# A mixture-of-experts block in fp32 pairs: all low parts of the mixer's weights on VectorE, and another order of the splits

### What is the reference?

```python
h = rms_norm(x, norm_mix_g)
q, k, v, u, g = split(h @ w_in)                   # w_in is 1024 x 4096
attn = moba_attention(q, k, v, rel_bias)          # 8 heads of 64, causal, one block of 256 keys
pooled = (causal_multiscale_pool(u) @ pool_w per group) * pool_scale
gates = sigmoid(g.reshape(b, s, 2, d))
merged = gates[:, :, 0] * (attn @ w_o_attn) + gates[:, :, 1] * (pooled @ w_o_pool)
x = x + merged @ w_out
hf = rms_norm(x, norm_ffn_g)
x = x + moe_ffn(hf, ...)                          # w_gate_up 32 x 1024 x 2048, w_down 32 x 1024 x 1024
x = x + sigmoid(rms_norm(x, norm_ple_g) @ w_ple_gate) * (p @ w_ple_proj)
return rms_norm(x, norm_final_g)
```

### What does the change do?

GpSimd makes no low parts any more: VectorE makes all of them, in the order in which ScalarE makes the high parts. The high parts of w_o units 0, 3 and 1 are made during the w_in products, and that of w_o unit 2 after the evacuations of the turned probabilities. On VectorE the low parts of w_o units 0 and 3 come during w_in, and those of units 1 and 2 after those evacuations. The low part of w_out unit 0 stands ahead of the w_o products' evacuations, and those of units 2 and 3 behind the merge. The waits of TensorE ask for the same units as before.

```diff
--- before.py
+++ after.py
@@ -40,8 +40,9 @@
     + [(1, 12), (2, 11), (3, 7), (4, 8)]
 U_O, U_OUT = N_IN, N_IN + 4
 
-LO_ON_POOL = (U_O, U_O + 2, U_O + 3, U_OUT + 2, U_OUT + 3)
-LO_ON_DVE = [u for u in range(UNSPLIT, U_OUT + 4) if u not in LO_ON_POOL]
+
+HI_ORDER = tuple(range(UNSPLIT, 13)) + (U_O, 13, 14, 15, U_O + 3, U_O + 1, U_O + 2) + tuple(range(U_OUT, U_OUT + 4))
+LO_ORDER = HI_ORDER
 
 C_MIX, C_FFN, C_PLE, C_POOL, C_RW, C_BGU = 0, 8, 16, 24, 28, 28 + KD * E
 N_PACK = C_BGU + E * 16
@@ -191,7 +192,7 @@
         h_ready = [sem(f"h_ready{i}") for i in range(2)]
         h_hi_ready, h_lo_ready = sem("h_hi_ready"), sem("h_lo_ready")
         unit_used, hi_ready, lo_ready = sem("w_in_unit_used"), sem("weight_hi_ready"), sem("weight_lo_ready")
-        part_hi, pool_lo_ready = sem("merged_hi_ready"), sem("weight_lo_ready_from_pool")
+        part_hi = sem("merged_hi_ready")
         merged_full = sem("merged_full")
         v_out = sem("v_evacuated")
         bias_mm, bias_copied = sem("bias_mm"), sem("bias_copied")
@@ -246,14 +247,8 @@
             else:
                 eng.wait_ge(s_wout[(u - U_OUT) // 2], 32)
 
-        def split_in(u):
-            return u - UNSPLIT + 1
-
         def wait_lo(eng, u):
-            if u in LO_ON_POOL:
-                eng.wait_ge(pool_lo_ready, LO_ON_POOL.index(u) + 1)
-            else:
-                eng.wait_ge(lo_ready, LO_ON_DVE.index(u) + 1)
+            eng.wait_ge(lo_ready, LO_ORDER.index(u) + 1)
 
         def hi_of(u):
             return ring_split[PLACES[u][1]][:, :]
@@ -428,10 +423,6 @@
                 last = pool.tensor_tensor(pooled[:, j, :], pooled[:, j, :], u_t[:, j, :], ALU.subtract)
                 src = dst
             last.then_inc(pooled_ready, 1)
-            for u in LO_ON_POOL:
-                pool.wait_ge(hi_ready, split_in(u))
-                pool.tensor_tensor(lo_of(u), ring[:, PLACES[u][0], :], hi_of(u).bitcast(F32),
-                                   ALU.subtract).then_inc(pool_lo_ready, 1)
 
         @block.scalar
         def _(act):
@@ -485,16 +476,16 @@
                 g2 = g_t[:, 2 * i:2 * i + 2, :].rearrange("p c t -> p (c t)")
                 act.activation(g2, g2, ACT.Sigmoid).then_inc(g_out, 1)
             hi(10)
-            for i in range(5):
+            for i, units in enumerate(((11,), (12, U_O), (13,), (14, 15, U_O + 3), (U_O + 1,))):
                 g_sigmoid(i)
-                hi(11 + i)
+                for u in units:
+                    hi(u)
 
             for block, prob in enumerate((prob1, prob0)):
                 act.wait_ge(max_ready, block + 1)
                 for h in range(HEADS):
                     act.activation(prob[:, h, :], prob[:, h, :], ACT.Exp, bias=stat(40 + 8 * block + h),
                                    accum_out=stat(56 + 8 * block + h)).then_inc(exp_done, 1)
-            hi(U_O)
 
             for i in range(2):
                 act.wait_ge(pooled_done, i + 1)
@@ -508,7 +499,7 @@
                 act.wait_ge(probt_done, i + 1)
                 act.activation(prob_t[:, 4 * i:4 * i + 4, :].rearrange("p j q -> p (j q)"), bank(i),
                                ACT.Copy).then_inc(probt_out, 1)
-            hi(U_O + 1)
+            hi(U_O + 2)
             for i in range(5, 8):
                 g_sigmoid(i)
             act.wait_ge(probt_done, 6)
@@ -516,7 +507,7 @@
                 act.wait_ge(pv_done, i + 1)
                 act.activation(attn_hi[:, 2 * i:2 * i + 2, :].rearrange("p c t -> p (c t)"), bank(6 + i),
                                ACT.Copy).then_inc(attn_hi_out, 1)
-            for u in range(U_O + 2, U_OUT + 4):
+            for u in range(U_OUT, U_OUT + 4):
                 hi(u)
 
             for jj in range(4):
@@ -1003,7 +994,7 @@
             tt(h_lo, h_t, h_hi.bitcast(F32), ALU.subtract).then_inc(h_lo_ready, 1)
 
             def lo(u):
-                dve.wait_ge(hi_ready, split_in(u))
+                dve.wait_ge(hi_ready, HI_ORDER.index(u) + 1)
                 tt(lo_of(u), ring[:, PLACES[u][0], :], hi_of(u).bitcast(F32), ALU.subtract).then_inc(lo_ready, 1)
             dve.wait_ge(rms_sqrt, 1)
             dve.reciprocal(row256[:, :], row256[:, :]).then_inc(row_ready, 1)
@@ -1056,12 +1047,20 @@
 
             for i in range(8):
                 scale_g(i)
-                if i < 5:
-                    lo(11 + i)
+                if i == 0:
+                    lo(11)
+                if i == 1:
+                    lo(12)
+                    lo(U_O)
                 if i == 2:
+                    lo(13)
                     masked_scores(0, prob1, ps[:, 0:4 * BANK], bias)
                 if i == 3:
+                    lo(14)
+                    lo(15)
+                if i == 4:
                     maxima(0, prob1)
+                    lo(U_O + 3)
                 if i == 5:
                     masked_scores(1, prob0, ps[:, 4 * BANK:6 * BANK], bias[:, :, P:T])
                     maxima(1, prob0)
@@ -1083,18 +1082,18 @@
                 dve.tensor_copy(prob_t[:, 4 * i:4 * i + 4, :].rearrange("p j q -> p (j q)"),
                                 bank(i)).then_inc(probt_out, 1)
             lo(U_O + 1)
+            lo(U_O + 2)
             for i in range(2):
                 dve.wait_ge(attn_hi_out, i + 1)
                 tt(attn_lo[:, 2 * i:2 * i + 2, :].rearrange("p c t -> p (c t)"), bank(6 + i),
                    attn_hi[:, 2 * i:2 * i + 2, :].rearrange("p c t -> p (c t)").bitcast(F32),
                    ALU.subtract).then_inc(attn_out, 1)
+            lo(U_OUT)
             dve.wait_ge(g_out, 8)
             for jj in range(4):
                 dve.wait_ge(po_done, jj + 1)
                 m = mid[:, jj * BANK:(jj + 1) * BANK]
                 chain(tt(m, bank(jj), g_t[:, 8 + 2 * jj:10 + 2 * jj, :].rearrange("p c t -> p (c t)"), ALU.mult))
-                if jj == 0:
-                    lo(U_OUT)
             lo(U_OUT + 1)
             for jj in range(4):
                 dve.wait_ge(ao_done, jj + 1)
@@ -1107,6 +1106,8 @@
                 tt(merged_lo[:, 2 * jj:2 * jj + 2, :].rearrange("p c t -> p (c t)"), m,
                    merged_hi[:, 2 * jj:2 * jj + 2, :].rearrange("p c t -> p (c t)").bitcast(F32),
                    ALU.subtract).then_inc(merged_ready, 1)
+            lo(U_OUT + 2)
+            lo(U_OUT + 3)
             dve.wait_ge(s_x, 16)
 
             def turned_evac(n, b, col, view, first=0, chunks=KD):
```

### What did one profiled run look like?

The page is one execution under the profiler, slowest core; times in us unless marked ns, Lnnn a source line. Parts: engine busy times, 40 slices in busy tenths (PEclk is TensorE's granted clock), DMA queues, the critical chain, the costliest instruction groups (busy, mean ns, idle before and its releaser), DMA issues.

```text
span 1162.0 us, 13678 instructions
## 1 busy us (share of the span) xinstructions
PE 1062.6 (91%) x5354; PEld 476.6 (41%) x5354; DVE 357.8 (31%) x603; ACT 203.6 (18%) x312; POOL 48.1 (4%) x39
## 2 busy tenths in 40 slices
PE   7998888999999999999999999999999999999987
PEld 6998873333333333333333333333333333333333
DVE  5547655222232222222222222222222222222313
ACT  4345612111111100111111110111111111111124
POOL 1321510000000000000000000000000000000000
PEclk9999998999999999999999999999999999999989
DMA  8665577999999999999999999999999999999910
GB/s 313 237 259 226 208 301 309 396 428 429 428 430 428 430 428 429 428 429 428 429 429 428 429 428 430 428 430 428 429 428 429 428 428 429 429 428 428 419 47 36
DMA packets 38135, 440.91 MB, mean 379 GB/s; under 512 B 4384, under 2 KB 7328, under 8 KB 8672
## 3 DMA queue, kind: packets, MB, share of 16 engines
q1 hardware_dynamic: 37536, 438.86, 90.0%
q10 hardware_dynamic: 576, 1.72, 0.4%
HBM read 437.95 MB, written 2.62 MB: 379 GB/s over the span
## 4 chain that ended last, share of the span: by engine, by line
DMA 51%; PE 43%; DVE 3%; ACT 1%; POOL 1%; issue 1%; SPq 0%; DVEq 0%; ACTq 0%
DMA ring<-in_w_down 50%; PE ps L653 41%; POOL ring_split L433 1%; PE ps L893 1%; DVE mid_split L1107 1%; DMA ring<-in_w_in 1%; DVE mid L1104 0%; PE ps L850 0%; DVE ring L1054 0%; PE ps L782 0%; PE ps L749 0%; ACT ring_split L464 0%; PE ps L857 0%; ACT hfn_split L524 0%; DVE xg L1102 0%
## 5 line engine op out<-in xcount | busy, mean ns | idle before, releaser
L653 PE MATMUL ps<-ring,xg 128*64 128x512 f32 x2048 | 446.5, 594 | 0.9 <-DVE xg L1185 0.9
L653 PE MATMUL ps<-ring,mid 128*64 128x512 f32 (+1 forms) x1088 | 262.1, 599 | 61.8 <-DMA ring<-in_w_down 60.5
L653 PEld LDWEIGHTS ps<-ring,xg 128*64 128x64 f32 x2048 | 144.2, 137 | 298.7 <-issue 297.6
L1185 DVE TENSOR_TENSOR xg<-ps,consts 128x512 f32<-128x512 f32 x32 | 22.1, 692 | 654.8 <-PE ps L850 654.8
L653 PEld LDWEIGHTS ps<-ring,mid 128*64 128x64 f32 (+1 forms) x1088 | 81.4, 140 | 220.1 <-issue 131.3
L570 ACT ACTIVATE gu_sb<-ps 128x1024 f32<-128x1024 f32 x32 | 32.7, 1023 | 446.8 <-PE ps L653 446.8
L1215 DVE TENSOR_TENSOR acc<-acc,ps 128x1024 f32<-128x1024 f32 x66 | 77.4, 1214 | 12.1 <-PE ps L653 12.1
L653 PE MATMUL ps<-acc_split,ring_split 128*128 128x256 f32 x384 | 69.8, 283 | 0.0
L580 ACT ACTIVATE y_sb<-ps 128x512 f32<-128x512 f32 x32 | 19.1, 597 | 272.9 <-PE ps L653 272.9
L653 PE MATMUL ps<-y_sb,sel 64*128 64x512 f32 x256 | 63.6, 615 | 0.7 <-ACT y_sb L580 0.7
L653 PE MATMUL ps<-hfn,pick 128*64 128x512 f32 x256 | 62.2, 607 | 0.8 <-DVE pick L1172 0.8
(11 more groups left out here) (167 smaller groups left out, 633.6 us busy)
## 6 DMA issues: line engine op xcount, KB each, us to landing
ring<-in_w_gate_up SPq DMA_DIRECT2D x120, 2048.0 KB, 24.7
ring<-in_w_down SPq DMA_DIRECT2D x62, 2048.0 KB, 25.5
ring<-in_w_gate_up SPq DMA_DIRECT2D x16, 1024.0 KB, 7.5
ring<-in_w_in SPq DMA_DIRECT2D x15, 1024.0 KB, 5.4
ring<-in_w_out SPq DMA_DIRECT2D x4, 1024.0 KB, 4.8
ring<-in_w_down SPq DMA_DIRECT2D x4, 1024.0 KB, 10.1
ring<-in_w_ple_gate SPq DMA_DIRECT2D x4, 1024.0 KB, 9.1
ring<-in_w_o_pool SPq DMA_DIRECT2D x2, 1024.0 KB, 7.3
```

What stands on the lines that cost most here:

```text
L653: return pe.matmul(o, l, r, start=start, stop=stop, **kw)
L1185: tt(xg[:, h, :, :].rearrange("p (a c) s -> p a c s", a=2), bank(6).rearrange("p (c a s) -> p a c s", c=4, a=2), consts[:, C_FFN:C_FFN + K ...
```

### How fast was the old version?

| | |
|---|---|
| median of 3 runs | 1165.28 us (1164.43 to 1166.08) |
| the profiled execution's own time | 1163.76 us |
| its span in the profile | 1162.0 us |
| TensorE busy | 1062.6 us, 91% |
| VectorE busy | 357.8 us, 31% |
| ScalarE busy | 203.6 us, 18% |
| GpSimd busy | 48.1 us, 4% |
| chain that ended last | DMA 51%, TensorE 43%, VectorE 3%, GpSimd 1% |

### What happened to the run time?

| | before | after |
|---|---|---|
| median of 4 runs each | 1164.86 us (1163.93 to 1166.08) | 1152.15 us (1151.07 to 1152.60) |
| the profiled execution's own time | 1163.76 us | 1152.45 us |
| its span | 1162.0 us | 1150.7 us |
| GpSimd busy | 48.1 us | 21.8 us |
| VectorE busy | 357.8 us | 356.6 us |

The account below looks back on a forecast made before the run. The experts' weight transfers, at 428 GB/s, were taken to set the end, starting earlier as the mixer shortens. Savings of 3 + 3.3 + 4.9 = 11.2 us gave 1154.3 us, between 1150.5 and 1159.5.

Parts of the forecast that it names:

- The three savings that were named: In the mixer: softmax's last product keeps 3 us, TensorE's w_o product waits 3.3 us, the merge 4.9 us; sum 11.2 us.
- The softmax's last product: On VectorE beside a GpSimd subtraction: 5.25 us to about 1.2 us, 4 us less, of which 3 us kept.
- The delay of w_in: Split of w_o unit 0 waits for a late weight, pushing the gates' scaling back about 2 us; part reaches TensorE.
- The w_o products: TensorE's attention-branch products no longer wait 2.97 us for GpSimd; with the small wait before the first product, 3.3 us.
- The merge: Low part and the add before it: about 6 us go, 4.9 us kept behind ScalarE's and VectorE's w_out work.
- The way to the end: From mixer to end: a shorter mixer starts the experts' weight stream earlier, and the end moves by the same amount.

### Why was the prediction right, and which of its terms were off?

The prediction said 1154.3 us (1150.5 to 1159.5), 11.2 us faster; measured were 1152.15 us, 12.7 us faster. The main cause is that GpSimd makes no low parts any more. With all of them on VectorE and the high parts in the old order the kernel took 1151.2 us against 1165.9 us, so the engine gives the whole gain without w_o's early splits. With the new order and GpSimd on its five units it took 1158.1 us. The two overlap, and the order adds nothing that was measured on top of the engine.

The three savings that were named are the ones that the traces show. That the total is only 1.5 us from the forecast is in part luck: one term was too good by 1 us and one that saves 2.5 us was missing. (1154.3 and 11.2 us also start from 1165.5 us, 0.2 us above the median that was known.)

1. **The softmax's last product.** It was expected to lose 4 us and keep 3 of them, as w_in would end about 1 us later. It lost 4.03 us (5.25 to 1.22 us), but w_in ended 2.05 us later: ScalarE waited until 79.0 us for the first w_o unit to land, VectorE's scaling of the gates slid with it, and TensorE stood still from 97.6 to 99.2 us. Net 2.0 us. The delay of w_in was named in the forecast and taken at half its size.

2. **TensorE's clock behind the stall.** This term was missing, and is the largest error. While VectorE's product was held up, TensorE was idle for 4.3 us and the granted clock fell to 0.50 (1.2 GHz), so that the 24 transposes of the probabilities took 5.38 us. After the change the clock stays at 1.00 (2.4 GHz) and they take 2.84 us: 2.5 of the 2.9 us by which the pool branch's products gained further. With one w_o unit alone moved off GpSimd the clock stays at 1.00 there and the transposes take 2.84 us too; the same holds with nothing moved and GpSimd's subtractions cut into eighths, where the product took 1.47 us. So the low clock goes with the stall and not with GpSimd being at work. The kernel with the one unit moved is 6.1 us faster (1159.8 us), but its time proves less than its transposes, as TensorE's waits and clock changed further on as well.

3. **The w_o products.** Forecast 3.3 us: TensorE's wait of 2.97 us for GpSimd ahead of the attention branch's products goes, and one of 0.3 us ahead of the pool branch's. Both waits are gone. Between the two branches 3.20 us were gained, and the 0.3 us came ahead of them. That step held.

4. **The merge.** Forecast 4.9 us, measured 4.65 us. Its first add and first low part lose 3.16 + 4.27 - 2 x 0.69 = 6.1 us, and part goes to ScalarE's three high parts and VectorE's w_out unit 1, which stand ahead, as was said. In the changed kernel GpSimd would cost more here than in the kernel before: with the low parts of w_out units 2 and 3 alone put back on it the kernel took 1160.0 us, 7.9 us more than the changed one. Its first subtraction then begins 0.4 us ahead of the merge, and both operations wait one out (4.40 and 4.19 us).

5. **The way to the end.** The gain was to pass in full to the end. In the traces it does not: the merge ended 12.74 us earlier, but the profiled spans differ by 11.3 us. 1.6 us are lost on the way, as the second expert's products ran at the lower clock for some 3 us (0.50 from 203 to 205 us) and took 20.92 us instead of 19.27 us. That the medians differ by 12.7 us, like the merge, does not show the step right: the profiled execution of before is 1.1 us faster than its kernel's median. Of 20 further runs of the kernel before, the nine with a mean granted clock of 0.989 or 0.990 took 1163.05 to 1164.93 us; of the eleven with 0.986 to 0.988 ten took 1165.13 to 1168.00 us. So the runs that set its median probably had a lower clock somewhere too; no trace shows where.

Two windows of the changed kernel there (busy PE, PEld, DVE, ACT, POOL, then the granted clock, DMA share and GB/s):

```profile
203.00:204.00 1.00, 1.00 (x4) 0.24 (x2) 1.00 (x2) 0.00 (x0) 0.00 (x0) 0.50 0.99 426
204.00:205.00 1.00, 1.00 (x4) 0.24 (x2) 1.00 (x2) 0.00 (x0) 0.00 (x0) 0.50 0.95 410
```

Why the clock falls there is open. Seven kernels were profiled, one execution each. The kernel before and the one with the new order and GpSimd kept (1158.1 us) have 19.27 us there, the other five 20.91 to 20.96 us. It may be what set 1158.1 us apart from the 1160.0 us with only w_out units 2 and 3 on GpSimd, as both have the same slow merge. That is not shown.

**How GpSimd slows VectorE.** It does not take a share of a rate; VectorE waits for its instruction to end. Before the change the softmax's product ended at 115.07 us, 1.1 us after GpSimd's subtraction (109.48 + 4.50 = 113.98), which is about the product's own time. With each subtraction cut into eight pieces and nothing moved, the three slow operations, this product and the merge's first add and low part, fell from 5.25, 3.16 and 4.27 us to 1.47, 1.15 and 1.08 us.

It goes both ways: GpSimd's instruction waits for VectorE's as well. In the kernel before, first two operations of VectorE, then two of GpSimd (start, duration):

```profile
131.54 3.16 DVE L1007 TENSOR_TENSOR ring_split<-ring,ring_split 128x2048 fp32r<-128x2048 f32 x1 [3.08 <-ACT ring_split L464]
...
143.14 3.16 DVE L1104 TENSOR_TENSOR mid<-mid,xg 128x512 f32<-128x512 f32 x1
```

```profile
132.51 6.61 POOL L433 TENSOR_TENSOR ring_split<-ring,ring_split 128x2048 fp32r<-128x2048 f32 x1
...
145.71 5.07 POOL L433 TENSOR_TENSOR ring_split<-ring,ring_split 128x2048 fp32r<-128x2048 f32 x1
```

VectorE's low part at 131.54 us ends at 134.70 us and the subtraction of 6.61 us beside it 4.42 us later, at 139.12 us; the add ends at 146.30 us and the subtraction of 5.07 us 4.48 us later. Each of the two took its usual 4.5 us behind VectorE's instruction. TensorE's wait of 2.97 us was for the one of 6.61 us, so about 2.1 us of it (6.61 - 4.50) came from VectorE holding up GpSimd. The operation of the merge that reads PSUM took 0.68 to 0.69 us in each of the five traces in which GpSimd ran beside it; the slowed ones above read two operands from SBUF (the tiles other than `ps`). The Trainium skill, SBUF — State Buffer, "Who interferes with whom", states that the port pair which VectorE shares with GpSimd is an exclusive lock, that a VectorE instruction with two SBUF inputs contends with a GpSimd instruction that reads SBUF, and that one with at most one SBUF input, outside the 2-port modes, does not; the order of issue decides who blocks. The durations above agree. One operation with a single tensor operand was slow too: with the new order and GpSimd kept, a scaling of 128x8 numbers took 1.68 us instead of 0.17 us and ended with GpSimd's subtraction (102.99 against 102.95 us). Why is not shown.

GpSimd is also slow itself: a subtraction that waited for nothing took 4.50 us where VectorE took 2.29 us. Cut into eighths it was slower still, TensorE waited 7.0 us, and of what VectorE won little stayed (1162.3 us against 1164.9 us), in part because TensorE's clock was low in the first two experts of that run as well. The Trainium skill, GPSIMD Engine Reference, "Elementwise — side-by-side cycle accounting", gives 4497 ns on GpSimd and 2293 ns on VectorE for a two-input add of 2048 fp32 columns; the fastest subtraction of before, 4.50 us, and VectorE's 2.29 us agree.

### What carries over to other kernels?

A helper engine can cost more than it takes off: five subtractions moved to VectorE made the kernel 12.7 us faster with VectorE's busy time unchanged, since the old one held its waits for GpSimd. When an operation is several times its usual length in a trace, compare its end with the ends of the GpSimd instructions beside it, and whether it reads SBUF twice. And price a stall with the clock behind it: this one cost 4 us on its own and 2.5 us more in the transposes that came after.

### What did the runs show of the hardware that was not expected?

- Beside a GpSimd subtraction, VectorE's operations on two SBUF operands end about their own usual time after the GpSimd instruction: 0.55 us for those of 0.69 us (141.31 and 146.27 us against 140.76 and 145.72 us), 1.1 us for the one of 1.22 us, 2.15 us for one of 2.29 us. The trace counts the wait as their own busy time.
- The reverse holds too: a GpSimd subtraction that began during such an operation ended 4.4 to 4.5 us after it, and showed as 5.0 to 6.6 us.
- Cutting a GpSimd subtraction of 2048 columns (4.50 us) into eight of 256 makes it 6.53 us. A piece takes 0.74 us (the median); those beside a VectorE operation of the kind above take longer.
- In a gap of TensorE of 4.26 us the granted clock fell to 0.50, for 6.8 us. It stayed at 1.00 behind the gaps of 1.6 us in the changed kernel and in the one with the old order. The length of the gap alone does not settle it: in the kernel with one w_o unit moved it fell for 3.4 us behind a gap of 2.2 us. Of three gaps of 3.0 us it fell at the end of one (new order, GpSimd kept) and stayed at 1.00 at two (the kernel before; w_out units 2 and 3 back on GpSimd).
